# Context groups placed between the groups of other heads in both attentions of the gridded layers

## The diff under test

The list of items is made in another order: grid groups of heads 0 and 1, context group 0, grid group 2, context group 1, grid group 3, context groups 2 and 3. In the second gridded layer the order stays 0, 1, 2, 3. The queries of the neighbourhood attention are split for the first two groups only before it begins; at the end of a grid group of head h follow the context queries of head h and, for heads 0 and 1, the grid queries of head h + 2. This holds for both gridded layers.

```diff
--- before.py
+++ after.py
@@ -130,10 +130,19 @@
 
 def att_items(l):
 
-    its = [Item(h, t, False, h, t, 4) for h in range(4) for t in range(4)]
-    if l == 0:
-        its += [Item(h, t, True, 4 + h, t, 2) for h in range(4) for t in range(2)]
+    order = [(0, 0), (1, 0), (0, 1), (2, 0), (1, 1), (3, 0), (2, 1), (3, 1)]
+    groups = [(h, of_ctx) for h, of_ctx in order if l == 0 or not of_ctx]
+    its = [Item(h, t, bool(of_ctx), g, t, 2 if of_ctx else 4) for g, (h, of_ctx) in enumerate(groups)
+           for t in range(2 if of_ctx else 4)]
     return its, 24 * l, 8 * l
+
+
+def prepared_with(first_of, it):
+
+
+    if it.ctx or it.pos != it.size - 1:
+        return []
+    return [x for x in first_of if x.head == it.head and x.ctx or x.head == it.head + 2 and not x.ctx and it.head < 2]
 
 
 def build(nc, d, out):
@@ -1535,8 +1544,7 @@
                 act.wait_ge(qz_zero, 4 * (l + 1))
                 nqz_his(first_of[0])
                 act.copy(nakc_hi[:], nakc[:]).then_inc(nk_hi, 1)
-                for it in first_of[1:4]:
-                    nqz_his(it)
+                nqz_his(first_of[1])
                 act.wait_ge(ss_ready, l + 1)
                 act.activation(y_std[:, 0:T, :], y_ss[:, 0:T, :], ACT.Sqrt, bias=eps_t[:, 0:1],
                                scale=1.0 / HD).then_inc(ystd_ready, 1)
@@ -1555,9 +1563,8 @@
                 for i in range(N_):
                     if i + 1 < N_:
                         na_exps(i + 1, its[i + 1])
-                    if its[i].pos == its[i].size - 1 and its[i].group + 4 < len(first_of):
-
-                        nqz_his(first_of[its[i].group + 4])
+                    for it in prepared_with(first_of, its[i]):
+                        nqz_his(it)
                     take_pt(i, its[i], na_t, na_pt, na_pv)
                     if i == 6:
                         hi(n + 9)
@@ -2214,8 +2221,7 @@
                 nqz_los(first_of[0])
                 dve.wait_ge(nk_hi, 2 * l + 2)
                 dve.tensor_tensor(nakc_lo[:], nakc[:], nakc_hi[:].bitcast(F32), ALU.subtract).then_inc(nk_split, 1)
-                for it in first_of[1:4]:
-                    nqz_los(it)
+                nqz_los(first_of[1])
                 na_max(0, its[0])
                 na_max(1, its[1])
                 for i in range(N_):
@@ -2237,8 +2243,8 @@
                             mask_bias(its[i + 2].head)
                         dve.wait_ge(na_exp, i0 + i + 1)
                         na_max(i + 2, its[i + 2])
-                    if its[i].pos == its[i].size - 1 and its[i].group + 4 < len(first_of):
-                        nqz_los(first_of[its[i].group + 4])
+                    for it in prepared_with(first_of, its[i]):
+                        nqz_los(it)
                     if i == 6:
                         lo(n + 9, (n + 9) % 2)
                 na_take(its[-1])
```

## The computation

```python
def diff_attend(q1, q2, k1, k2, v, lam):
    s1 = jnp.einsum('bqhd,bkhd->bhqk', q1, k1).astype(jnp.float32) * scale
    s2 = jnp.einsum('bqhd,bkhd->bhqk', q2, k2).astype(jnp.float32) * scale
    p = jax.nn.softmax(s1, axis=-1) - lam * jax.nn.softmax(s2, axis=-1)
    return jnp.einsum('bhqk,bkhd->bqhd', p.astype(v.dtype), v)
...
        y_b = neighbourhood_attention(q, k, v, na_kc, na_vc, na_rpb[l], rows)   # 512 queries, keys: grid and context
        o_d = diff_latent(q, k, v, df_kc, df_vc, lam, cos, sin)                 # 512 queries, keys: grid and context
        y = jnp.concatenate([y_a, y_b, y_c, y_d], axis=-1) @ w_out[l]
        if not last:
            yc_b = dense_attention(heads(pc[..., COL_NA:COL_NA + gw]), na_kc, na_vc).reshape(bsz, -1, gw)
            oc_d = diff_attend(qc[..., :DIFF_QK_DIM], qc[..., DIFF_QK_DIM:], df_kc[..., :DIFF_QK_DIM],
                               df_kc[..., DIFF_QK_DIM:], df_vc, lam)
```

## The kernel as it stood

| | |
|---|---|
| median of 3 runs | 3142.24 us (3125.89 to 3142.29) |
| the profiled execution, its own time | 3145.21 us |
| its span in the trace | 3143.5 us |
| PE busy, share of the span | 2983.8 us, 95% |
| DVE busy | 1691.6 us, 54% |
| ACT busy | 1001.6 us, 32% |
| mean granted clock of TensorE | 0.949 of full speed |
| chain that ended last | PE 86%, DVE 5%, ACT 2% |

### Its profile

One profiled execution on the slowest core, in us unless ns is written; L12 is line 12 of the kernel. 1 busy time (PEld: TensorE's weight loads), 2 busy tenths in 40 slices (PEclk: granted clock), 3 DMA queues, 4 the chain that ended last, 5 costly groups with the idle time before them and its releaser, 6 DMA issues.

```text
span 3143.5 us, 39805 instructions
## 1 busy us (share of the span) xinstructions
PE 2983.8 (95%) x15825; PEld 2551.1 (81%) x15825; DVE 1691.6 (54%) x2280; ACT 1001.6 (32%) x1397; POOL 106.5 (3%) x150
## 2 busy tenths in 40 slices
PE   7999999999999999999878999999999978899998
PEld 6888787978778888789767878888887967778887
DVE  5655655444556766454575555454555147454454
ACT  3333333232343222322364232221213225432222
POOL 0000000000001100000000000000000000000000
PEclk7999999999999999889878989999998987999999
DMA  6333344535235534222420213233322151123332
GB/s 218 124 121 110 124 147 149 167 104 161 76 114 155 164 123 135 87 88 87 122 53 14 81 34 94 82 94 95 101 61 74 55 128 33 41 67 101 100 100 74
DMA packets 269999, 318.99 MB, mean 101 GB/s; under 512 B 25323, under 2 KB 236667, under 8 KB 269852
## 3 DMA queue, kind: packets, MB, share of 16 engines
q1 hardware_dynamic: 243676, 232.83, 24.2%
q0 software_dynamic: 19456, 72.00, 7.4%
q10 hardware_dynamic: 6720, 12.06, 1.2%
HBM read 294.05 MB, written 11.27 MB: 97 GB/s over the span
## 4 chain that ended last, share of the span: by engine, by line
PE 86%; DVE 5%; ACT 2%; DVEq 2%; SPq 2%; issue 2%; DMA 1%; ACTq 0%
PE psum L585 25%; PE psum L586 24%; PE psum L587 24%; PE psum L934 3%; PE psum L672 2%; SPq L541 2%; PE psum L944 2%; PE psum L714 1%; PE psum L760 1%; ACT pt L1508 1%; PE psum L828 1%; PE psum L747 1%; PE psum L684 1%; PE psum L806 0%; PE psum L975 0%
## 5 line engine op out<-in xcount | busy, mean ns | idle before, releaser
L1665 DVE TENSOR_TENSOR w_lo<-raw,w_hi 128x2048 fp32r<-128x2048 f32 (+1 forms) x244 | 435.2, 1784 | 436.9 <-ACT w_hi L1122 330.6
L585 PE MATMUL psum<-hs_hi,w_hi 128*128 128x512 f32 x1632 | 649.1, 398 | 17.1 <-DVE hs_lo L1657 8.5
L586 PE MATMUL psum<-hs_hi,w_lo 128*128 128x512 f32 x1632 | 642.4, 394 | 0.0
L587 PE MATMUL psum<-hs_lo,w_hi 128*128 128x512 f32 x1632 | 641.9, 393 | 0.0
L585 PEld LDWEIGHTS psum<-hs_hi,w_hi 128*128 128x128 f32 x1632 | 311.1, 191 | 88.3 <-issue 19.3
L587 PEld LDWEIGHTS psum<-hs_lo,w_hi 128*128 128x128 f32 x1632 | 310.6, 190 | 66.3
L586 PEld LDWEIGHTS psum<-hs_hi,w_lo 128*128 128x128 f32 x1632 | 311.0, 191 | 64.5 <-issue 1.0
L1719 DVE SCALAR_TENSOR_TENSOR ada_acc<-ada_raw,csil,ada_acc 128x512 f32<-128x512 f32 x392 | 279.6, 749 | 43.6 <-DMA ada_raw<-in_w_ada 24.6
L585 PE MATMUL psum<-mid_hi,w_hi 128*128 128x512 f32 x768 | 299.4, 390 | 0.0
L586 PE MATMUL psum<-mid_hi,w_lo 128*128 128x512 f32 x768 | 299.1, 390 | 0.0
L587 PE MATMUL psum<-mid_lo,w_hi 128*128 128x512 f32 x768 | 298.8, 389 | 0.0
(11 more groups left out here) (329 smaller groups left out, 4698.9 us busy)
## 6 DMA issues: line engine op xcount, KB each, us to landing
raw<-in_w_in SPq DMA_DIRECT2D x56, 1024.0 KB, 5.2
ada_raw<-in_ada_w POOLq DMA_DIRECT2D x96, 512.0 KB, 4.3
raw<-in_w_ff SPq DMA_DIRECT2D x48, 1024.0 KB, 5.5
raw<-in_w_ff SPq DMA_DIRECT2D x96, 512.0 KB, 3.4
ada_raw<-in_w_ada POOLq DMA_DIRECT2D x32, 512.0 KB, 4.7
raw<-in_w_in SPq DMA_DIRECT2D x24, 512.0 KB, 5.0
ada<-in_w_ada SPq DMA_DIRECT2D x4, 2048.0 KB, 18.7
raw<-in_w_ret_out SPq DMA_DIRECT2D x16, 512.0 KB, 3.4
```

Source lines behind the costliest of these rows:

```text
L585: pe.matmul(dst, lhi, rhi, start=start, stop=False)
L586: pe.matmul(dst, llo, rhi, start=False, stop=False)
L587: return pe.matmul(dst, lhi, rlo, start=False, stop=stop)
L1665: dve.tensor_tensor(w_lo[par][:, 0:kt], raw[par][:, 0:kt], w_hi[par][:, 0:kt].bitcast(F32), ALU.subtract).then_inc(lo_done, 1)
```

## Measured

Slower: a run takes 0.85% more time than it did.

The changed kernel takes 3167.62 us (median of 4 runs, 3161.84 to 3169.61) against 3140.7 us before (4 runs, 3125.89 to 3142.29): a ratio of 1.0085 with a 95% interval of 1.006 to 1.0111. It is slower by about 27 us, outside the predicted range.

The account below looks back on a forecast made before the run. The prediction took VectorE to bound the differential attention's full-clock grid items and TensorE the neighbourhood attention. Gains of 4 us and 1 us summed to 5 us, all on the critical path: 3142 - 5 = 3137 us, range 3124 to 3149 us.

Parts of the forecast that it names:

- VectorE bounds the differential attention: First gridded layer's differential attention: grid items at the full clock are bound by VectorE, busy 35.69 of 39 us.
- packed at 92% in the new order: Differential attention, first gridded layer: VectorE's 17.95 us of work would take 19.6 us, not 30; bound 10.4 us, 4 counted.
- still fall somewhere: Differential attention: context steps give TensorE less to do, so the clock should still fall; 4 us counted of the 10.4.
- mixing gives little: Neighbourhood attention, bound by TensorE: a context step grows by what the grid step beside it loses, so little gain.
- the shorter tail: End of the neighbourhood attention: four context items instead of eight, against a mean clock of 0.84 over 24 us; 1 us gained.
- fewer splits of queries ahead of the attention save nothing: Before the neighbourhood attention: two query splits fewer save nothing, since the first scores wait for the key split.
- the moved splits cost nothing in the second gridded layer: Second gridded layer: its order stays, and two query splits moved into its attention were expected to cost nothing.
- The strongest way to the other side: Thinner mix holds TensorE at half clock for eight more grid steps: 9 us more, 3151 us; over 0.5% slower: chance 0.04.

## Afterwards

### Why the prediction was wrong

The main cause: placed between grid groups, the short context items leave engines that work in order without anything to overlap the group changes with, and TensorE's gaps there lower its granted clock for the heavy grid items behind them. In the first gridded layer's differential attention the clock is the larger part: of 13.6 us about 4 are the order at the full clock (an estimate, worked out below), and the rest is the clock. In the neighbourhood attention VectorE's work at a group change (4.32 of 4.64 us) leaves TensorE idle, and the clock falls behind that. In the traces the two attentions of the first gridded layer took 170.3 us before, from first mix to last exponential, and 189.6 us after: 19.3 of the 22 us by which the spans differ. Both attentions lose: with the new order in the differential attention alone the kernel ran at a ratio of 1.0032 (interval 1.0014 to 1.0051), in the neighbourhood attention alone at 1.0035 (1.0016 to 1.0054), and with both at 1.0085 (1.006 to 1.0111).

- **That VectorE bounds the differential attention, and that its work could be packed at 92% in the new order, for a gain of up to 10.4 us of which 4 were counted.** This step failed, in its sign: the attention became 13.6 us longer. VectorE's work did stay (17.36 us for a grid group with a context group, 17.26 in the old order), but at the same full clock the pair took 21.33 us and not 19.08. Behind a grid group, taking its outputs must wait for the last value product. Where grid items followed, VectorE filled that time with 1.75 us of maxima and a long mix and was idle for 0.14 us; where context items followed, it sat idle for 2.63 us. With the take moved behind the next item's maxima that step fell from 6.80 to 5.32 us at the same clock. The old order has one such change, the new one three. The 92% came from a row of grid items that follow each other, and did not carry over to a mixed row.
- **That the clock would "still fall somewhere".** The direction was seen, the price was not. Before, the clock was at 1.00 in the steps of two whole grid groups, and the light context items, which lose little with a slow TensorE (seven of their steps took 23.2 us at 0.50, and 20.1 us at 1.00 with extra products on TensorE), stood behind all of the heavy ones. After, TensorE had 2.04 us without work ahead of the second item of a context pair, the clock was at 0.50 in the next grid steps, and a grid group with a context group took 27.55 us and not the 21.33 us that it took with the gaps filled by products nobody needs. With such products in both orders the attention took 89.3 us in the new and 81.8 us in the old one. These 7.5 us are not all order: at the full clock two more changes from a grid group to a context item at 1.8 to 2.25 us each make about 4, and the filled new order had also lost its clock ahead of the first context item, in four steps that took 19.29 us and 14.32 us at the full clock. This price varies: three kernels whose differential attention was in the new order without filling took 99.5, 94.1 and 89.0 us for it, by how soon the clock came back, and two in the old order 85.9 and 88.6 us. That the order costs time rests on the repeated runs, not on these phases alone.
- **That the neighbourhood attention is bound by TensorE, so that mixing gives little, and the shorter tail gives 1 us.** This failed: it became 5.7 us longer. The mean clock of 0.84 over its last 24 us, which stood for the tail, left nothing to win: the clock was at 1.00 until 1724.5 us, when the last exponential had started, and only behind that at 0.50, and in the changed kernel it fell at the same place (1745.0 us). The kernel before, in the two parts of these 24 us (length, busy us of PE, PEld, DVE, ACT and POOL, granted clock, DMA):

```profile
1708.00:1724.50 16.50, 12.88 (x97) 10.88 (x96) 4.51 (x15) 7.73 (x25) 0.00 (x0) 1.00 0.01 1
1724.50:1732.00 7.50, 5.72 (x22) 4.57 (x23) 1.35 (x5) 2.43 (x7) 0.00 (x0) 0.50 0.00 0
```

  The count of TensorE's work left out VectorE's chain behind a grid group: two splits of queries (0.42 and 0.69 us), the take (0.42 us), the mask of the next head (1.08 us) and its maxima (0.70 and 0.96 us), all while TensorE has a context item. VectorE was busy 4.32 of 4.64 us there and TensorE 0.59 of the next 1.64, and then the clock fell to 0.63. With the new order in this attention alone it took 78.1 us, as in the changed kernel. Begun at the same clock of 0.50 it took 75.5 us in the new order and 68.1 us in the old; with the masks of heads 2 and 3 moved into the grid steps 70.6 us.
- **That fewer splits of queries ahead of the attention save nothing, and that the moved splits cost nothing in the second gridded layer.** The first part held: 12.0 us from the last mix to the first exponential, before and after. The second is not settled: that attention took 51.9 us in the changed kernel, and 49.7 to 51.9 us in four others with the moved splits, against 48.9 to 49.6 us in three with the splits ahead of it. Where it took over 51 us, the clock fell once more in its second half.
- **The strongest way to the other side: grid steps at the half clock, 9 us more and 3151 us.** The mechanism was right and the size too small: 3151 us stands against 3167.62 us measured. It counted eight steps at 1.1 us in one attention, and left out the idle time at the group changes and the whole of the second attention. The 1.1 us came from a step of 3.9 us at the full clock, read between two value products; between its mixes a whole grid group took 14.38 us there, 3.6 us a step, and the half clock cost 6.2 us for four grid items and a context pair. Slower by over 0.5%, as was measured, had a chance of 0.04; this way, at 0.3%, would have stayed within 0.5%.

The experiments leave open why the changed kernel is slower than its two parts together, by 0.18% or 6 us. The intervals of the parts are as wide as that, and the same phase with the same code differed by up to 11 us between two kernels (the first layer's neighbourhood attention in the new order took 86.5 and 75.5 us in two kernels that differ only in the differential attention).

The Trainium skill, page "TensorE: Matmul & The Clock Gate", section "A second HAM failure mode: psum-queue depth-cycling", tells of a kernel whose TensorE idled shortly and often between groups of products, and whose clock went back and forth between 1.2 and 2.4 GHz, with throughput lost between the bursts. By that description the mixed order should swing and not settle, and the traces agree: granted clocks of 1.00, 0.50 and 1.00 again within 24 us of the differential attention, where the kernel before held 1.00 for 37.5 us and then 0.50 for 44.4 us, and of 1.00, 0.63 and 0.92 in three steps of the neighbourhood attention.

### What to carry to other kernels

Before light items are moved between heavy ones, look at what each engine has to do between the last heavy item and the take of its group: the work that hides that wait is often the next heavy item, and a sum of busy times does not show it. TensorE's clock belongs to the order as well: here light items at the end of a phase lost it where it cost little, and the same items in the middle lost it for the heavy steps behind them. And where a step is bound by one engine at 92%, that share belongs to the sequence it was read from, so try the worst group change at both clock levels before counting on it.

### What was not expected of the hardware

- Extra instructions changed the time far from where they stood. In the three kernels with extra products in TensorE's gaps the stretch from the end of the first gridded layer's attentions to the second layer's took 843.2 to 843.7 us, in the five others 850.0 to 852.8 us. In those five TensorE pauses twice there (1.8 to 2.2 us) with no wait that the profile shows, in the first gridded layer's feed-forward loop of three passes, and in the kernel before the mean clock over the 30 us around each pause is 0.94; in the three with the extra products there is no such row. The waits of the kernel before, and the instruction queue in part 3 of the page, before (as after) and in the changed kernel with the extra products:

```profile
PE psum L585 <- issue: 4.3, 2, 2.2
```

```profile
q8 instruction: 109, 1.79, 0.2%
```

```profile
q8 instruction: 92, 1.51, 0.2%
```

  The longer program read less code (92 packets and not 109). The Trainium skill, page "Runtime: NRT & Kernel Launch", section "Instruction fetch mechanics", says that a taken branch to code outside the part at hand holds the engine until that code is read. The loop and the number of packets agree with it, but no run here moved the code alone, so the cause of the pauses is only argued.
- A higher clock at the start of a phase was no gain. The neighbourhood attention's first five steps took 18.6 us in the kernel after, beginning at 1.00, and 15.6 us with the masks moved, beginning at 0.50: TensorE was busy 41% and 31% of two of the early steps at 1.00, the clock then fell, and the heavy steps ran at 0.60 and 0.70; at 0.50 the same early work kept it busy longer, and the heavy steps ran at 1.00.
- The fall and return of the clock need not follow the change that is studied: in the changed kernel the fall at 1581.2 us came just ahead of the first score of a context item (1581.7 us). The kernel before with the extra products had such a fall at the same step and was back at 1.00 after 3.4 us, among grid items; the changed kernel, with context items behind it, only 13.7 us later.
